# Block 1's up projection with stationary weights and both activation parts as one streamed operand

### What does this kernel compute?

```python
gate_logit = (gate_lr @ w_gla_gate_up[i] + b_gla_gate[i])       # gate_lr: 16 columns of h @ w_in
...
h = rms_norm(x, norm_ffn_w[i])                                  # x: 256 x 2048
u = causal_depthwise_conv(h @ w_ffn_up[i], w_ffn_conv[i], b_ffn_conv[i])   # w_ffn_up: 2048 x 11264, 3 taps in time
u_gate, u_val = jnp.split(u, 2, axis=-1)
x = x + (jax.nn.gelu(u_gate) * u_val) @ w_ffn_down[i]           # w_ffn_down: 5632 x 2048
```

### What was edited?

In block 1's up projection the weights become the stationary operand: 128 x 128 of WH or WL are loaded, and the activations are streamed. AH and AL now lie side by side in one tile A, so WH takes both in one 512-column product (AH·WH in the left 256 columns of PSUM, AL·WH in the right 256), and WL takes AH alone in a product of 256 columns. u comes out with its columns on partitions and the tokens along the free axis, so the turns of u go. ScalarE copies the right half out, VectorE adds the left half, and GpSimd multiplies by the row of 1/rms, which TensorE spreads over the partitions once. Weight chunks hold 4 x 128 rows by 256 columns. Gelu and what follows work on half as many columns, twice as often. The gate projection uses the same scheme with WGH and WGL side by side: 16 products of 512 columns instead of 48 of 256.

```diff
-        AH = sb("AH", [P, KT, T], F32R)
-        AL = sb("AL", [P, KT, T], F32R)
+        A = sb("A", [P, KT, 2, T], F32R)
+        AH, AL = A[:, :, 0, :], A[:, :, 1, :]
...
+            def load_narrow(w, kt, cols, base, j, it, per):
+
+                n = base + j
+                sp.wait_ge(hi_done, n + per * it - RING + 1)
+                sp.wait_ge(lo_done, n + per * it - RING + 1)
+                sp.dma_start(WR[:, n % RING].rearrange("p a (b n) -> p (a b) n", n=T),
+                             w[kt * P:(kt + 4) * P, cols].rearrange("(a p) n -> p a n", p=P)
+                             ).then_inc(w_loaded[n % RING], 16)
...
-                tile(w_up, n * NT, KT, C_UP1, 0, n, 16)
-                tile(w_up, n * NT + FF, KT, C_UP1, 8, n, 16)
+                for half in range(2):
+                    for part in range(2):
+                        for q in range(4):
+                            load_narrow(w_up, 4 * q, bass.ds(n * NT + (part * FF + half * T), T), C_UP1,
+                                        8 * half + 4 * part + q, n, 16)
...
+            pool.wait_ge(inv_row_done, 1)
+            for n in range(4 * (FF // NT)):
+                pool.wait_ge(acc_free[n % 2], A_UP1 + n // 2 + 1)
+                pool.tensor_tensor(U[:, n % 2], U[:, n % 2], wide(inv_row[:], [P, 2, T]), ALU.mult).then_inc(u_ready, 1)
...
-                    pe.matmul(tp[:, 0, 0:T], WGH[:, cols], AH[:, k], start=(k == 0), stop=False)
-                    pe.matmul(tp[:, 0, 0:T], WGH[:, cols], AL[:, k], start=False, stop=False)
-                    mm = pe.matmul(tp[:, 0, 0:T], WGL[:, cols], AH[:, k], start=False, stop=(k == KT - 1))
+                    cols = slice(k * 2 * RANK, k * 2 * RANK + P)
+                    mm = pe.matmul(tp[:, 0, :], WGS[:, cols], A[:, k].rearrange("p h t -> p (h t)"), start=(k == 0),
+                                   stop=(k == KT - 1))
...
-            def turn_u(a, it, first):
...
+            def narrow_tile(j0, a, count, it=None, between=None):
+
+                pe.wait_ge(acc_free[a], count if it is None else count + 2 * it)
+                for q in range(4):
+                    n = C_UP1 + j0 + q
+                    pe.wait_ge(lo_done, (n if it is None else n + 16 * it) + 1)
+                    high = WH[:, n % RING].rearrange("p a (b n) -> p (a b) n", n=T)
+                    low = WL[:, n % RING].rearrange("p a (b n) -> p (a b) n", n=T)
+                    for k in range(4):
+                        kt = 4 * q + k
+                        for f in range(2):
+                            o, cols = acc[:, a, f, :], slice(f * P, (f + 1) * P)
+                            if kt == 0:
+                                pe.matmul(o, high[:, k, cols], both(kt), start=True, stop=False)
+                            pe.matmul(o[:, 0:T], low[:, k, cols], AH[:, kt], start=False, stop=False)
+                            if kt:
+                                mm = pe.matmul(o, high[:, k, cols], both(kt), start=False, stop=(kt == KT - 1))
+                    mm.then_inc(chunk_used, 1)
...
-                act.activation(U[:, a, 0, :], acc[:, a, 0, :], ACT.Copy, scale=inv[:, N_F1, 0:1])
-                act.activation(U[:, a, 1, :], acc[:, a, 1, :], ACT.Copy, scale=inv[:, N_F1, 1:2]).then_inc(acc_free[a], 1)
+            def evac_low(a, half, it):
+
+                act.wait_ge(chunk_used, C_UP1 + 8 * half + 4 * a + 4 + 16 * it)
+                act.activation(U[:, a], acc[:, a, :, T:2 * T], ACT.Copy).then_inc(u_low, 1)
...
+            def evac_u(a, half, it):
+
+                dve.wait_ge(u_low, 4 * it + 2 * half + a + 1)
+                dve.tensor_tensor(U[:, a], acc[:, a, :, 0:T], U[:, a], ALU.add).then_inc(acc_free[a], 1)
```

More of the change, by code:

```diff
@@ L76 @@
 A_UP1 = A_OUT1 + 2
-A_DOWN1 = A_UP1 + 11
+A_DOWN1 = A_UP1 + 22
 A_PROJ = A_DOWN1 + 2
@@ L217, in two_blocks_kernel @@
         LM = sb("LM", [P, TB, GLA_KW], at=late_a + 4096)
-        glT = sb("glT", [RANK, T], at=late_a + 8192)
+        glT = sb("glT", [2 * RANK, T], at=late_a + 8192)
         LA = sb("LA", [P, TB, GLA_KW], at=late_b)
-        wgu = sb("wgu", [RANK, GLA_KW], at=late_b + 4096)
+        wgu = sb("wgu", [2 * RANK, GLA_KW], at=late_b + 4096)
         bgb = sb("bgb", [P, GLA_KW], at=late_b + 6144)
@@ L235, in two_blocks_kernel @@
         ST = sb("ST", [P, 3, GLA_HEADS, GLA_DV], at=o2 + 16384)
-        WGH = sb("WGH", [P, KT * RANK + P - RANK], F32R, at=o2 + 28672)
-        WGL = sb("WGL", [P, KT * RANK + P - RANK], F32R, at=o2 + 30208)
+        WGS = sb("WGS", [P, KT * 2 * RANK + P - 2 * RANK], F32R, at=o2 + 28672)
+        wg_halves = WGS[:, 0:KT * 2 * RANK].rearrange("p (k h n) -> p k h n", h=2, n=RANK)
+        WGH, WGL = wg_halves[:, :, 0, :], wg_halves[:, :, 1, :]
         osq = sb("osq", [P, TB, GLA_HEADS], at=o2 + 31744)
@@ L257, in two_blocks_kernel @@
         o3 = base + 2 * FKT * T * 4
-        U = sb("U", [P, 2, TB, NT], at=o3)
-        CV = sb("CV", [P, 2, 4, T], at=o3 + 8192)
+        U = sb("U", [P, 2, 2, T], at=o3)
+        CV = sb("CV", [P, 2, 2, T], at=o3 + 4096)
+        DG = sb("DG", [P, TB, P], at=o3 + 8192)
+        inv_row = sb("inv_row", [P, 1, T], at=o3 + 9216)
         SG = sb("SG", [P, TB, NT], at=o3)
@@ L276, in two_blocks_kernel @@
         o4 = base + TB * GATES2 * 4 + TB * 2 * D * 4
-        QT2 = sb("QT2", [P, PAIRS, T], at=stationary + 8192)
+        QT2 = sb("QT2", [P, PAIRS, T], at=stationary + 16384)
         KD = sb("KD", [P, TB, KV_HEADS, 2, HD], at=stationary + 24576)
@@ L290, in two_blocks_kernel @@
         dist = sb("dist", [P, 2 * P], at=o4 + 32960)
-        QT3 = sb("QT3", [P, PAIRS, T], at=stationary + 8192)
-        KT3 = sb("KT3", [P, PAIRS, T], at=stationary + 24576)
+        QK3 = sb("QK3", [P, PAIRS, 2, T], at=stationary + 16384)
+        QT3, KT3 = QK3[:, :, 0, :], QK3[:, :, 1, :]
         SM = sb("SM", [P, 4, SCORES_FREE], at=base)
@@ L336, in two_blocks_kernel @@
         p_in, vec_turned, vec_ready = sem("p_in"), sem("vec_turned"), sem("vec_ready")
-        u_turned, c_init, tap1, conv_done, gelu_done, h_ready, h_hi, h_lo = (
-            sem("u_turned"), sem("c_init"), sem("tap1"), sem("conv_done"), sem("gelu_done"),
+        u_low, u_ready, inv_spread, inv_row_full, inv_row_done = (
+            sem("u_low"), sem("u_ready"), sem("inv_spread"), sem("inv_row_full"), sem("inv_row_done"))
+        c_init, tap1, conv_done, gelu_done, h_ready, h_hi, h_lo = (
+            sem("c_init"), sem("tap1"), sem("conv_done"), sem("gelu_done"),
             sem("h_ready"), sem("h_hi"), sem("h_lo"))
@@ L355, in two_blocks_kernel @@
         masks_r = sem("masks_r")
+        gate_half = sem("gate_half")
         m_ready = sem("m_ready")
@@ L488, in _ @@
             pool.dma_start(WG[:], w_in[:, GATE1:GATE1 + RANK].rearrange("(k p) n -> p k n", p=P)).then_inc(gate_in, 16)
-            pool.dma_start(wgu[:], w_gate_up).then_inc(gla_in, 16)
+            for half in range(2):
+                pool.dma_start(wgu[half * RANK:(half + 1) * RANK, :], w_gate_up).then_inc(gla_in, 16)
             pool.dma_start(bgb[:], b_gate.partition_broadcast(P)).then_inc(gla_in, 16)
@@ L501, in _ @@
                                pattern=[[0, TB * GLA_HEADS], [1, P]], channel_multiplier=-1).then_inc(at_masked, 1)
-            pool.wait_ge(h_lo, FF // NT)
+            pool.wait_ge(inv_row_done, 1)
+            for n in range(4 * (FF // NT)):
+                pool.wait_ge(acc_free[n % 2], A_UP1 + n // 2 + 1)
+                pool.tensor_tensor(U[:, n % 2], U[:, n % 2], wide(inv_row[:], [P, 2, T]), ALU.mult).then_inc(u_ready, 1)
+            pool.wait_ge(h_lo, 1 + 2 * (FF // NT))
             pool.dma_start(pin[:], p.rearrange("(a p) n -> p a n", p=P)).then_inc(p_in, 16)
@@ L573, in x_cols, with turn_ahead @@
                 return X[:, tb, kt * P:(kt + 1) * P]
-            def turn_ahead(src, group, ready, q0):
+            def turn_ahead(src, group, ready, q0, count=4):
                 def go(q):
-                    if q0 <= q < q0 + 4:
+                    if q0 <= q < q0 + count:
                         turn(src, group, [q - q0], ready)
@@ L694, in gla_slot @@
                     pe.wait_ge(gate_v, 1)
-                    pe.wait_ge(gla_in, 32)
+                    pe.wait_ge(gla_in, 48)
                     for tb in range(TB):
@@ L808, in _ @@
             four_tiles(y1_cols, G_Y1 - 4, ZH, ZL, C_OUT1, A_OUT1, lambda n: (yg_done, n - 1), ahead=True,
-                       after=turn_ahead(x_cols, G_F1, slices_of(A_OUT1), 2))
-            def turn_u(a, it, first):
[L814 to L842, removed]
+                       after=turn_ahead(x_cols, G_F1, slices_of(A_OUT1), 2, 6))
+            def narrow_tile(j0, a, count, it=None, between=None):
[15 more added lines that the diff above has]
+                    mm.then_inc(chunk_used, 1)
+                    if between is not None:
+                        between(q)
@@ new lines, in both, with last_groups, spread_inv @@
+            def both(kt):
```

(156 more changed lines are left out.)

1 line of the change is left out of this document (removed).

### Where does the old version spend its time?

The page is one execution under the profiler, slowest core; times in us unless marked ns, Lnnn a source line. Parts: engine busy times, 40 slices in busy tenths (PEclk is TensorE's granted clock), DMA queues, the critical chain, the costliest instruction groups (busy, mean ns, idle before and its releaser), DMA issues.

```text
span 2635.9 us, 34745 instructions
## 1 busy us (share of the span) xinstructions
PE 2609.2 (99%) x12034; PEld 2134.1 (81%) x12034; DVE 1464.0 (56%) x1775; ACT 1321.5 (50%) x1690; POOL 21.7 (1%) x45
## 2 busy tenths in 40 slices
PE   8999999999999999999999999999999999999998
PEld 7777788888888888888887777888888888888886
DVE  5556655666666654455756655455545454544454
ACT  5444446565665643345644465544554445454443
POOL 1000000000000000000000000000000000000000
PEclk9999999999999999999999999999999999999999
DMA  6644556666566566665665554665666666666664
GB/s 212 215 146 148 160 182 181 187 181 188 175 196 185 184 195 192 193 198 190 179 175 150 157 146 144 193 194 181 184 190 187 189 189 190 192 184 207 193 195 147
DMA packets 256310, 479.47 MB, mean 182 GB/s; under 512 B 15299, under 2 KB 33845, under 8 KB 255953
## 3 DMA queue, kind: packets, MB, share of 16 engines
q1 hardware_dynamic: 254624, 471.93, 58.8%
q0 software_dynamic: 1584, 6.16, 0.7%
HBM read 475.93 MB, written 2.10 MB: 181 GB/s over the span
## 4 chain that ended last, share of the span: by engine, by line
PE 97%; DVE 1%; ACT 1%; DMA 0%; issue 0%; ACTq 0%; SPq 0%; DVEq 0%
PE acc L540 30%; PE acc L542 30%; PE acc L541 30%; DVE WL L1426 1%; PE tp L568 1%; ACT WH L1025 1%; PE tp L637 1%; PE tp L822 1%; PE tp L629 1%; PE tp L619 1%; PE tp L671 0%; PE tp L987 0%; PE tp L927 0%; PE tp L911 0%; DMA WR<-in_w_in_dram 0%; PE tp L765 0%
## 5 line engine op out<-in xcount | busy, mean ns | idle before, releaser
L1426 DVE TENSOR_TENSOR WL<-WR,WH 128x1024 fp32r<-128x1024 f32 x892 | 1090.2, 1225 | 1046.7 <-ACT WH L1025 1044.5
L1025 ACT ACTIVATE WH<-WR 128x1024 fp32r<-128x1024 f32 x892 | 943.4, 1060 | 1224.3 <-PE acc L542 1211.3
L540 PE MATMUL acc<-WH,AH 128*128 128x512 f32 x2032 | 802.0, 395 | 2.4 <-DVE vec L1499 1.7
L542 PE MATMUL acc<-WH,AL 128*128 128x512 f32 x2032 | 792.6, 390 | 0.0
L541 PE MATMUL acc<-WL,AH 128*128 128x512 f32 x2032 | 792.0, 390 | 0.0
L540 PEld LDWEIGHTS acc<-WH,AH 128*128 128x128 f32 x2032 | 382.1, 188 | 87.3 <-issue 8.9
L542 PEld LDWEIGHTS acc<-WH,AL 128*128 128x128 f32 x2032 | 382.0, 188 | 80.9
L541 PEld LDWEIGHTS acc<-WL,AH 128*128 128x128 f32 x2032 | 382.4, 188 | 77.0 <-issue 0.2
L540 PE MATMUL acc<-WH,BH 128*128 128x512 f32 x704 | 274.5, 390 | 0.0
L542 PE MATMUL acc<-WH,BL 128*128 128x512 f32 x704 | 274.0, 389 | 0.0
L541 PE MATMUL acc<-WL,BH 128*128 128x512 f32 x704 | 273.9, 389 | 0.0
(11 more groups left out here) (269 smaller groups left out, 1585.2 us busy)
## 6 DMA issues: line engine op xcount, KB each, us to landing
WR<-in_w_in_dram SPq DMA_DIRECT2D x200, 512.0 KB, 3.7
WR<-in_w_ffn_up_dram SPq DMA_DIRECT2D x176, 512.0 KB, 3.9
WR<-in_w_ffn_down_dram SPq DMA_DIRECT2D x176, 512.0 KB, 4.3
WR<-in_w_ffn_in_dram SPq DMA_DIRECT2D x176, 512.0 KB, 3.7
WR<-in_w_out_dram SPq DMA_DIRECT2D x64, 512.0 KB, 3.6
WR<-in_w_in_dram SPq DMA_DIRECT2D x64, 256.0 KB, 3.0
WR<-in_w_ple_gate_dram SPq DMA_DIRECT2D x32, 512.0 KB, 4.3
WR<-in_w_branch_a_dram SPq DMA_DIRECT2D x16, 512.0 KB, 4.1
```

The lines of the kernel that those rows point to most:

```text
L540: pe.matmul(o, H[:, kt + k, cols], WH[:, s, k], start=begin, stop=False)
L542: mm = pe.matmul(o, L[:, kt + k, cols], WH[:, s, k], start=False, stop=end)
L1025: act.activation(WH[:, n % RING], WR[:, n % RING], ACT.Copy).then_inc(hi_done, 1)
L1426: dve.tensor_tensor(WL[:, n % RING], WR[:, n % RING], WH[:, n % RING].bitcast(F32), ALU.subtract).then_inc(lo_done, 1)
```

### What were the times without the change?

| what | value |
|---|---|
| time, median of 3 runs | 2639.12 us (2638.83 to 2639.65) |
| profiled execution: time / span | 2637.68 us / 2635.9 us |
| TensorE (PE) busy | 2609.2 us, 99% |
| VectorE (DVE) busy | 1464.0 us, 56% |
| ScalarE (ACT) busy | 1321.5 us, 50% |
| GpSimd (POOL) busy | 21.7 us, 1% |
| weight queue's share of 16 DMA engines | 58.8% |
| chain that ended last | PE 97%, nearly all in the three products of `chunk` |

### What did the forecast say?

TensorE was taken to bound the kernel. 1.3 us less in each of eleven iterations (15 us) and 2 us less for the gate made 17 us, giving 2622.5 us, range 2616 to 2631 us.

### What happened to the run time?

New time over old: 0.9983, so close to no change.

Over 18 runs each the kernel took 2633.73 us after the change and 2637.97 us before: a ratio of 0.9983, with a 95% interval of 0.9977 to 0.9989. It is faster by 4.2 us (0.2%), a quarter of the forecast 17 us, and slower than the stated range of 2616 to 2631 us. The profiled execution after the change has a span of 2631.4 us.

The account below looks back on a forecast made before the run.

Parts of the forecast that it names:

- What set the end, and that the kernel gets faster: Up-projection stretch: TensorE bounds the kernel, busy for all of 400 us; the chance of faster was put at 0.86.
- The rival, that weights in rows of 1 KB starve the ring of chunk buffers: Up projection's weight transfers: if half-long packets take as long, a chunk takes 3.4 us, kernel about 2725 us; slower 0.09.
- The gate: Gate projection on TensorE: 48 products, 5.7 us, become 16 wide ones, 3.6 us; 2 us less.
- The iteration before, turns of u included: Block 1's up projection before the change: a tile takes about 22.7 us, turns 1.0 us of it; an iteration 45.3 us.
- The price of the new products: Up projection after: 128 wide and 128 narrow products at 226 + 118 ns, 44.0 us an iteration, 1.3 us less.

### Why was the prediction wrong?

**What set the end, and that the kernel gets faster: right.** TensorE was taken to bound the up-projection stage, and it is busy for 400 us of 400 us there before and after, at a granted clock of 1.00. The other engines' new work (ScalarE's copy-out of 0.58 us and GpSimd's multiply of 1.3 us for each tile of 11.3 us) holds nothing up.

**The rival, that weights in rows of 1 KB starve the ring of chunk buffers: did not come.** Its condition was that a packet half as long takes as long. The DMA share of the stage fell from 0.62 to 0.60 with nearly twice the packets (74782 for 38365), and a 512 KB chunk landed in 3.6 us instead of 4.0. Its price was put too low besides: 16 chunks in 45.3 us are one every 2.8 us, not 2.7, and 2.8 us x 1.24 would be 3.5 us each, some 30 us more than the 2725 us named.

**The gate: right.** 48 products of 256 columns 118 ns apart became 16 of 512 columns, 5.7 us to 3.7 us, 2.0 us less where 2 us were forecast. The 16 are 233 ns apart and not 226; over so few that is 0.1 us.

**The iteration before, turns of u included: right.** Two tiles of 22.7 us, 45.3 us, were taken for it from the first and the last turn (a 128 x 128 transpose of u by TensorE), and the turns are gone after the change. ScalarE's copies of u out of PSUM gave the same: 22 tiles from 454.8 to 930.9 us, 22.7 us each.

**The price of the new products: the step that failed, and the main cause of the small gain.** The sum priced a pair of one 512-column and one 256-column product as 226 + 118 = 344 ns. Both figures were read to within 1 ns (from start to start the wide products are 227 ns apart), but each from a stretch in which all products have one length. Side by side they take 352.4 ns (1135 pairs in 400 us). With 1408 pairs that is 8.4 ns x 1408 = 11.8 us. The forecast's own terms, 1.3 us in each of eleven iterations and 2 us for the gate, come to 16 us; it had rounded them up to 17. Less 11.8 us they leave 4.5 us, and 4.2 us were measured. An iteration went from 45.3 to 45.1 us and not to 44.0.

What the runs show of that price. It is not where the operands come from: with weights or activations loaded, and weights or activations streamed, in all four combinations a tile of 32 pairs took 11.28 to 11.29 us. It is the company: with the same operands, tiles of wide products alone ran at 227 ns each and narrow products alone at 120 ns, 347 ns together, and a pair one after the other took 353 ns. In that pair the wide product is the slow one: in the changed kernel 0.22 to 0.24 us pass from its start to the next one, some 236 ns in the mean, and 0.12 us from the narrow one's. Weight loads have a part in it: with the streamed columns unchanged and 64 instead of 128 weight columns loaded for the wide product, or for both, the pair took 340 ns, less than any pair with all weight columns and the same streamed ones (346 to 353 ns). A kernel in which each of the four tiles loads fewer weight columns (pairs of 340 to 347 ns) took 2621.9 us, 12 us less than the changed kernel, so the price of the pair does reach the end. A short product of 192 or 128 columns instead of 256 left the pair at 345 and 340 ns, so it has a floor of about 340 ns here, 113 ns more than the wide product alone.

The Trainium skill's page "TensorE: Matmul & The Clock Gate", section "Back-to-back issue gap", says that in a stream of loads and products the spacing is set by both operations. That 64 weight columns for the wide product alone took the pair from 352 to 340 ns agrees. The section "LDWEIGHTS (loading the stationary operand)" of the same page of the Trainium skill puts a load at its columns divided by 1.2 in ns, which would be an estimate of 107 ns for 128 columns and 27 ns for 32. With 32 columns for both products the pair took 347 ns, and with 64 it took 340, so the length of the load alone does not explain what was measured.

What stays open is the mechanism of the excess in TensorE. A load that doesn't fit behind the narrow product would fit the floor, the 120 ns of narrow products among themselves and the 340 ns with 64 weight columns; it does not fit the 347 ns with 32 weight columns, nor short products of 320 and 384 streamed columns, where the pair took 380 and 413 ns, 12 to 16 ns more than the streamed columns cost at the wide product's rate. A fixed cost of changing between lengths fits the pairs with 320 and 384 columns, but not that groups of eight narrow and eight wide products still took 350 ns a pair and a pair with a product of 128 columns no less than 340. In those groups the first five wide products behind the narrow ones took 229 to 235 ns and the last three 226 to 228, so the excess outlasts the change of length and fades. It also takes several values for one order, 346 and 352 ns in neighbouring tiles of one run.

### What carries over to other kernels?

Where TensorE has no gap, price a new mix of products from a stretch that has the same mix, or leave room of a few per cent: here two distances from start to start that were right on their own were 2.4% short side by side (344 against 352.4 ns), and that took 12 of the 14 us that the stage was to give. Here splitting the work into more and shorter products with the same streamed columns was not free, though each length by itself looked so. Look for the price where it falls, in TensorE's pitch (the distance from one start to the next), before suspecting the queues and the other engines.

### What did the runs show of the hardware that was not expected?

- 512-column products in float32r with a new load each ran 227 ns apart in long runs of the up projection, but the gate's 16, which also are all wide, ran 233 ns apart. That was not followed up.
- Behind eight narrow products the wide ones were 234, 235, 229, 232 and 231 ns apart before they came back to 227. Why the effect lasts that long is open.
- A narrow product of 128 columns was no cheaper beside a wide one than 113 ns: the pair took 340 ns with 128 columns, 345 with 192 and 352 with 256.
- The identical sequence of products took 346 or 352 ns a pair within one run, in neighbouring tiles behind different products.
- Nearly twice as many packets, with weight rows of half the size, took no more of the DMA engines' time (0.60 of the stage after, 0.62 before).
